# Four of a mixer's norms summed over the channel chunks by eight matmuls of ones each, one product per row in a norm's last part, and new durations in the planner

### What is the reference?

```python
def rmsnorm(x, g):
    xf = x.astype(jnp.float32)
    y = xf * lax.rsqrt(jnp.mean(xf * xf, axis=-1, keepdims=True) + EPS)
    return (y * g.astype(jnp.float32)).astype(x.dtype)

def norm_modulate(x, g, shift, scale):
    return rmsnorm(x, g) * (1 + scale) + shift

# D_MODEL 1024, D_FF 2816, BATCH 4, SEQ 4096, CTX_LEN 256, DEPTH 2
for l in range(DEPTH):
    h = h + 0.5 * mx[:, 2] * swiglu(norm_modulate(h, norm_ffn1[l], mx[:, 0], mx[:, 1]), ...)
    hc = ...                                   # the context tokens, the same
    n = norm_modulate(h, norm_mix[l], mx[:, 3], mx[:, 4])
    nc = norm_modulate(hc, norm_mix[l], mc[3], mc[4])
    kc, vc = context_kv(nc, w_in[l])
    h = h + mx[:, 5] * mix_latent(n, kc, vc, ...)   # pooling mixer and windowed attention
    ...
    h = h + 0.5 * mx[:, 8] * swiglu(norm_modulate(h, norm_ffn2[l], mx[:, 6], mx[:, 7]), ...)
return rmsnorm(h, norm_final)
```

### Which lines change?

- `rstd_pe_steps` is new. For four norms of each mixer (tiles 4, 1, 2 and 3) the squares are written as bf16 and eight matmuls of ones, one for each chunk, add them up in one PSUM bank, held from the first to the Ln. There are no adds on VectorE. Tiles 4 and 1 square on ScalarE as before; tiles 2 and 3 now square on VectorE instead of GpSimd.
- `apply_steps` multiplies a row of a tile once over all its columns; only the scale and shift is done by ranges.
- In the planner, the durations of ScalarE's affine, VectorE's and GpSimd's operations, of a DMA issue and the latency after an operation are changed, and the cost of a table switch is added once the candidate is chosen instead of before.
- The norms of tiles 2 and 3 are made after `gring[0] = [6, 7]`, as before their matmuls took a bank of that pair.

```diff
--- before.py
+++ after.py
@@ -114,22 +114,20 @@
     def op(self, eng, fn, reads=(), writes=(), n=512, cost="", order=(), acq=()):
         table = None
         if eng == "act":
-            dur = 0.18 + n / 1200.0 + (0.1 if cost == "affine" else 0.0)
+            dur = 0.18 + n / 1200.0 + (0.2 if cost == "affine" else 0.0)
             table = cost if cost in ("silu", "ln") else None
         elif eng == "dve":
-            dur = 0.08 + n / 1000.0 if cost == "psum" else 0.06 + n / 1100.0
-            if cost == "bf":
-                dur = 0.06 + n / 1500.0
+            dur = 0.13 + n / 1400.0 if cost == "bf" else 0.18 + n / 1000.0
         else:
-            dur = 0.1 + n / 470.0
-        self.recs.append(Rec(eng, "op", fn, reads, writes, order, dur, 0.12, table, None, 0, acq))
+            dur = 0.15 + n / 430.0
+        self.recs.append(Rec(eng, "op", fn, reads, writes, order, dur, 0.15, table, None, 0, acq))
 
     def mm(self, pairs, reads, writes, dur, acq=(), order=()):
 
         self.recs.append(Rec("pe", "mm", pairs, reads, writes, order, dur, 0.35, None, None, 0, acq))
 
     def dma(self, eng, name, out, in_, reads=(), writes=(), nbytes=4096, order=(), acq=()):
-        dur = 0.55 if eng == "pool" else 0.1
+        dur = 0.55
         self.recs.append(Rec(eng, "dma", (out, in_), reads, writes, order, dur, 0.1, None, name, nbytes, acq))
 
 
@@ -229,8 +227,6 @@
                     if t is None:
                         continue
                     t = max(t, ready[i], teng[e])
-                    if r.table and table[0] != r.table:
-                        t += 1.28
                     cand.append((t, i, got))
                     if tmin is None or t < tmin:
                         tmin = t
@@ -238,6 +234,8 @@
                     continue
                 lim = tmin + self.SLACK[e]
                 t, i, got = min((c for c in cand if c[0] <= lim), key=lambda c: c[1])
+                if recs[i].table and table[0] != recs[i].table:
+                    t += 1.28
                 if pick is None or t < pick[0]:
                     pick = (t, i, got, e)
             assert pick is not None, (low, recs[low].eng, recs[low].kind, recs[low].name)
@@ -497,6 +495,7 @@
         gTt = [at_x(37120, BF16, [NJ, 512]), at_x(59648, BF16, [NJ, 512]), at_x(82176, BF16, [NJ, 256])]
         wo_s = [at_x(93440 + 5632 * i, BF16, [NJ, 128]) for i in range(2)]
         scb = [T(A, sq[i].off, BF16, [D]) for i in range(2)]
+        sqb = [T(A, sq[i // 2].off + 1024 * (i % 2), BF16, [512]) for i in range(4)]
         cbf = T(A, acc.off, F32, [D])
         assert accb.off == acc.off + 2048 and rstd.off == accb.off + 1024
         nset = [(acc, accb, rstd), (at_x(104704, F32, [512]), at_x(106752, BF16, [512]), at_x(107776, F32, [512])),
@@ -684,26 +683,50 @@
 
             return [lambda k=k: step(k) for k in range(8)] + [fin]
 
+        def rstd_pe_steps(c0, n, sq_eng):
+
+            bk = gbank()
+            b, r = bk.v(0, 0, n), rstd.at(slice(0, n))
+
+            def step(k):
+                h = hT.at(k, slice(c0, c0 + n))
+                o = sqb[cnt["sq"] % 4].at(slice(0, n))
+                cnt["sq"] += 1
+                if sq_eng == "act":
+                    S.op("act", lambda e: e.activation(o.ap, h.ap, AF.Square), reads=[h], writes=[o], n=n)
+                else:
+                    S.op(sq_eng, lambda e: e.tensor_tensor(o.ap, h.ap, h.ap, ALU.mult), reads=[h], writes=[o], n=n)
+                S.mm(lambda: [(b.ap, ones.ap, o.ap, k == 0, k == 7)], reads=[ones.at(), o], writes=[b], dur=mmt(n), order=[r] if k == 0 else ())
+
+            def fin():
+                S.op("act", lambda e: e.activation(r.ap, b.ap, AF.Ln, bias=epsb.ap[:, 0:1], scale=1.0 / D),
+                     reads=[b, epsb.at()], writes=[r], n=n, cost="ln")
+                S.op("act", lambda e: e.activation(r.ap, r.ap, AF.Exp, scale=-0.5), reads=[r], writes=[r], n=n, cost="ln")
+
+            return [lambda k=k: step(k) for k in range(8)] + [fin]
+
         def apply_steps(c0, n, i_norm, dst, eng="dve", ns=0, split=False):
             par = curp["par"]
             rstd = nset[ns][2]
             modraw, Amod = modraw_l[par], Amod_l[par]
             sh0 = 3 * i_norm * 8
 
-            def step(k, a, m, t):
-                off = a - c0
-                h, r, x, o = hT.at(k, slice(a, a + m)), rstd.at(slice(off, off + m)), tmp().v(m), dst(k, off, m)
-                S.op("pool" if split and k % 2 else eng, lambda e: e.tensor_tensor(x.ap, h.ap, r.ap, ALU.mult),
-                     reads=[h, r], writes=[x], n=m, order=[o])
-                mr, am = modraw.at(slice(sh0, sh0 + 8)), Amod.at(i_norm)
-                if split and k % 2:
-                    S.op("dve", lambda e: e.tensor_scalar(o.ap, x.ap, am.ap[:, k, t:t + 1], mr.ap[:, k, t:t + 1], ALU.mult, ALU.add),
-                         reads=[x, mr, am], writes=[o], n=m)
-                else:
-                    S.op("act", lambda e: e.activation(o.ap, x.ap, AF.Identity, bias=mr.ap[:, k, t:t + 1],
-                                                       scale=am.ap[:, k, t:t + 1]), reads=[x, mr, am], writes=[o], n=m, cost="affine")
-
-            return [lambda k=k, a=a, m=m, t=t: step(k, a, m, t) for k in range(8) for (a, m, t) in colset_ranges(c0, n)]
+            def step(k):
+                x, r, h = tmp(), rstd.at(slice(0, n)), hT.at(k, slice(c0, c0 + n))
+                xv = x.v(n)
+                ranges = [(a - c0, m, t, dst(k, a - c0, m)) for (a, m, t) in colset_ranges(c0, n)]
+                S.op("pool" if split and k % 2 else eng, lambda e: e.tensor_tensor(xv.ap, h.ap, r.ap, ALU.mult),
+                     reads=[h, r], writes=[xv], n=n, order=[y[3] for y in ranges])
+                for (off, m, t, o) in ranges:
+                    mr, am = modraw.at(sh0 + k, slice(t, t + 1)), Amod.at(i_norm, k, slice(t, t + 1))
+                    if split and k % 2:
+                        S.op("dve", lambda e, off=off, m=m, mr=mr, am=am, o=o: e.tensor_scalar(
+                            o.ap, xv.ap[:, off:off + m], am.ap, mr.ap, ALU.mult, ALU.add), reads=[xv, mr, am], writes=[o], n=m)
+                    else:
+                        S.op("act", lambda e, off=off, m=m, mr=mr, am=am, o=o: e.activation(
+                            o.ap, xv.ap[:, off:off + m], AF.Identity, bias=mr.ap, scale=am.ap), reads=[xv, mr, am], writes=[o], n=m, cost="affine")
+
+            return [lambda k=k: step(k) for k in range(8)]
 
         def norm_steps(c0, n, i_norm, dst, eng="dve", sq_eng="act", add_eng="dve", ns=0, split=False):
             return rstd_steps(c0, n, sq_eng, add_eng, ns) + apply_steps(c0, n, i_norm, dst, eng, ns, split)
@@ -853,8 +876,11 @@
                 v = cst.at(i, slice(0, n))
                 S.dma("sp", "cs%d" % i, v.ap, t[:, c0:c0 + n], writes=[v], nbytes=512 * n)
 
-        def a_norm(c0, n, nT, **kw):
-            return norm_steps(c0, n, 1, lambda k, o2, m: nT.at(k, slice(o2, o2 + m)), **kw)
+        def a_norm(c0, n, nT, pe=None):
+            dst = lambda k, o2, m: nT.at(k, slice(o2, o2 + m))
+            if pe:
+                return rstd_pe_steps(c0, n, pe) + apply_steps(c0, n, 1, dst)
+            return norm_steps(c0, n, 1, dst)
 
         def mix_head(l):
 
@@ -975,14 +1001,15 @@
             s2 = a_steps(1024, 512, 512, range(8, 12), nT1)
             s3 = a_steps(1536, 512, 512, range(12, 16), nT0)
             s3 += [lambda: pool_step(15)] + ([] if last else [lambda: pool_step(16)])
-            n1 = a_norm(512, 512, nT0)
-            n2 = a_norm(1024, 512, nT1, sq_eng="pool")
-            n3 = a_norm(1536, 512, nT0, sq_eng="pool")
-            interleave(s0, a_norm(t4[0], t4[1], nT1) + n1[:9])
+            n4 = a_norm(t4[0], t4[1], nT1, pe="act")
+            n1 = a_norm(512, 512, nT0, pe="act")
+            interleave(s0, n4 + n1[:9])
             cs_load(*t4)
             interleave(s4, n1[9:])
             cs_load(512, 512)
             gring[0] = [6, 7]
+            n2 = a_norm(1024, 512, nT1, pe="dve")
+            n3 = a_norm(1536, 512, nT0, pe="dve")
 
 
             blocks = list(range(16)) + ([] if last else [16, 17, 18])
```

### What did one profiled run look like?

One profiled execution on the slowest core, in us unless ns is written; L12 is line 12 of the kernel. 1 busy time (PEld: TensorE's weight loads), 2 busy tenths in 40 slices (PEclk: granted clock), 3 DMA queues, 4 the chain that ended last, 5 costly groups with the idle time before them and its releaser, 6 DMA issues.

```text
span 2758.5 us, 43664 instructions; the slowest of 8 cores (2747.7 to 2758.5 us)
## 1 busy us (share of the span) xinstructions
PE 2603.2 (94%) x15354; PEld 1354.1 (49%) x15354; DVE 1302.2 (47%) x2302; ACT 894.3 (32%) x1481; POOL 391.1 (14%) x540
## 2 busy tenths in 40 slices
PE   1989999998899999999999999999978999999996
PEld 0445555554343455555555555555543344446664
DVE  3573379225856698249443223322267562133324
ACT  3323222104577413121333112211147662123211
POOL 3110011001730021002000000000044300000000
PEclk9999999999999999999999999999999999999998
DMA  8783368441002297339632433253510214443723
GB/s 169 156 132 70 69 104 136 75 89 23 24 14 53 54 146 129 70 74 150 105 66 45 83 62 57 45 91 70 99 26 9 58 30 69 77 76 69 146 50 100
DMA packets 74254, 218.56 MB, mean 79 GB/s; under 512 B 8756, under 2 KB 12340, under 8 KB 73528
## 3 DMA queue, kind: packets, MB, share of 16 engines
q0 software_dynamic: 57600, 186.93, 40.2%
q1 hardware_dynamic: 16440, 28.83, 3.4%
HBM read 394.26 MB, written 8.39 MB: 146 GB/s over the span
## 4 chain that ended last, share of the span: by engine, by line
PE 85%; DVE 5%; issue 4%; DMA 3%; ACT 2%; POOL 0%; DVEq 0%; ACTq 0%; SPq 0%; POOLq 0%
PE ps L353 77%; PE ps L351 8%; DMA arena<-xT 2%; DVE arena L696 1%; DVE arena L675 1%; ACT arena L703 1%; DMA outT<-arena 0%; DVE arena L640 0%; ACT arena L1010 0%; DVE arena L1040 0%; DMA arena<-wab 0%; ACT arena L1038 0%; DVE arena L700 0%; DVE arena L1125 0%; DVE arena L887 0%
## 5 line engine op out<-in xcount | busy, mean ns | idle before, releaser
L353 PE MATMUL ps<-arena 128*128 128x512 bf16 (+6 forms) x13519 | 2531.6, 337 | 97.5 <-DMA arena<-wmod 17.6
L353 PEld LDWEIGHTS ps<-arena 128*128 128x128 bf16 (+2 forms) x13519 | 1221.9, 98 | 1221.1 <-issue 226.1
L351 PE MATMUL ps<-arena 128*128 128x512 bf16 (+5 forms) x1835 | 619.5, 349 | 40.8 <-DVE arena L675 34.5
L759 DVE TENSOR_TENSOR arena<-arena,ps 128x512 bf16<-128x512 f32 (+2 forms) x506 | 292.9, 582 | 725.6 <-PE ps L351 678.5
L757 ACT ACTIVATE arena<-ps 128x512 f32<-128x512 f32 (+2 forms) x506 | 258.4, 512 | 1030.7 <-PE ps L351 814.6
L716 DVE SCALAR_TENSOR_TENSOR arena<-ps,arena 128x512 f32<-128x512 f32 (+3 forms) x296 | 176.3, 608 | 417.1 <-PE ps L351 416.2
L640 DVE SCALAR_TENSOR_TENSOR arena<-arena 128x1024 bf16<-128x1024 bf16 x256 | 312.6, 1223 | 27.5 <-ACT arena L624 10.6
L670 ACT ACTIVATE arena<-arena 128x512 f32<-128x512 f32 (+3 forms) x272 | 148.5, 555 | 470.8 <-DVE arena L716 353.4
L351 PEld LDWEIGHTS ps<-arena 128*128 128x128 bf16 (+2 forms) x1835 | 178.8, 99 | 166.0 <-issue 51.9
L361 POOL DMA_DIRECT2D arena<-wab x176 | 93.1, 531 | 1021.3 <-PE ps L351 1017.2
L675 DVE TENSOR_TENSOR arena<-arena 128x512 f32<-128x512 f32 (+6 forms) x266 | 175.6, 662 | 105.5 <-ACT arena L670 83.3
(11 more groups left out here) (39 smaller groups left out, 334.8 us busy)
## 6 DMA issues: line engine op xcount, KB each, us to landing
arena<-wab POOLq DMA_DIRECT2D x176, 512.0 KB, 5.5
arena<-wo POOLq DMA_DIRECT2D x64, 704.0 KB, 6.4
arena<-wmodT POOLq DMA_DIRECT2D x128, 256.0 KB, 5.7
outT<-arena SPq DMA_DIRECT2D x24, 256.0 KB, 2.8
arena<-xT SPq DMA_DIRECT2D x2, 2560.0 KB, 21.3
arena<-win POOLq DMA_DIRECT2D x8, 640.0 KB, 12.0
arena<-xT SPq DMA_DIRECT2D x2, 2048.0 KB, 29.4
arena<-wmod POOLq DMA_DIRECT2D x16, 256.0 KB, 21.2
```

What stands on the lines that cost most here:

```text
L351: self.ops["pe"].append(lambda e, o=o, l=l, r=r, st=st, sp=sp: e.matmul(o, l, r, start=st, stop=sp).then_inc(h, 1))
L353: self.ops["pe"].append(lambda e, o=o, l=l, r=r, st=st, sp=sp: e.matmul(o, l, r, start=st, stop=sp))
L759: S.op("dve", lambda e, b=bs[1], sa=sa, g=g: e.tensor_tensor(g.ap, sa.ap, b.ap, ALU.mult), reads=[sa, bs[1]], writes=[g], n=n, cost="psum")
```

### How long did it take before?

| what | value |
|---|---|
| median of 3 runs | 2764.15 us (2760.69 to 2764.8) |
| the profiled execution's own time | 2760.1 us |
| span of its slowest core | 2758.5 us (cores 2747.7 to 2758.5) |
| PE busy | 2603.2 us, 94% |
| DVE busy | 1302.2 us, 47% |
| ACT busy | 894.3 us, 32% |
| POOL busy | 391.1 us, 14% |

### Did it help?

Change in run time: -0.74%.

The changed kernel took 2741.57 us, median of 4 runs (2740.34 to 2745.31), beside 2762.42 us for the kernel before in the same comparison: ratio 0.9926, 95% interval 0.9909 to 0.9943, so 20.9 us faster, about 0.75%. The prediction said 2752 us, 12 us faster; the time lies inside its range, and the gain is 1.7 times the one forecast.

A forecast was written before the change was run, and what follows sets the result against it. TensorE was taken to bound the kernel almost everywhere, but to wait on VectorE at the mixers' beginnings. The terms -18 + 6 + 2 - 2 summed to -12 us, giving 2752 us, between 2738 and 2767.

The forecast's parts named there:

- The place: Beginnings of the two mixers: TensorE waits there while VectorE is busy 16.7 to 19.5 us of 20; the gain was expected there.
- The clock's 2 us: TensorE's granted clock of 0.66 and 0.83 after the idle gaps should give back 2 us.
- About 9 us of each mixer's time, 18 in all: Mixers' beginnings: VectorE nearly the only limit, so 10 us less work a mixer saves about 9 us each, 18 in all.
- The price: Mixers' beginnings: each of the 14 adds taken from VectorE counted at 0.66 us, 9.3 us a mixer.
- about even: Tiles 2 and 3: squares replace adds on VectorE at about equal cost.
- matmuls beside attention: Half of the 56 added matmuls lie where TensorE is nearly full and cost 6 us.
- the held PSUM bank: Beside attention, each sum holds one of only two banks for eight squares, some 5 us; put at 2 us in all.
- The rival: Tiles 2 and 3: ordered matmuls of ones behind squares and one projection bank left stall TensorE; 2775 us, slower 0.14.

### Why was the prediction right, and where it was not?

**The main cause.** The launch got 20.9 us shorter, and a core's span (mean over the cores, which all numbers below compare) 18.7 us. Of these, 11.6 lie in the second mixer (323.0 to 311.4 us), 4.3 before the first mixer and only 2.4 in the first mixer with the FFN behind it. In the second mixer TensorE's idle time fell from 29.6 to 14.8 us, while one wait, for VectorE's copy of a projection out of PSUM (L914 before, L940 after), fell from 10.3 to 0.6. On core 4, at 2020 to 2160 us, first the kernel before, then the one with the planner's lines of the change alone (where the copy is L912), then the changed one (line, engine waited for: us in all, times, longest):

```profile
PE ps L353 <- DVE arena L914: 10.6, 5, 5.9
```

```profile
PE ps L351 <- DVE arena L912: 1.1, 2, 0.9
```

```profile
PE ps L351 <- DVE arena L940: 0.6, 1, 0.6
```

With the norms by matmuls and one product per row but the old durations it is 3.6 us. So two parts of the change take most of it away, each by itself: the planner's lines alone gave 15.2 us of core span (the new durations and latency without the table rule 15.6), the norms by matmuls with one product per row alone 13.8, both together 18.7. Other waits change too: with the planner's lines alone some grew, and the idle time of the second mixer fell to 23.5 us only, with the other part alone to 17.2. Within the second part it is the norms of tiles 2 and 3: putting them back (squares on GpSimd, adds on VectorE) cost 11.7 of the 13.8 us with the old planner, and 7.7 of the 18.7 with the new one.

How the longest of these waits, 5.9 us, comes about can be read in the kernel before, core 4, TensorE, then VectorE, then GpSimd:

```profile
2041.23 0.75 PE L353 MATMUL ps<-arena 128*128 128x128 bf16 x11 [5.93 <-DVE arena L914]
```

```profile
2035.71 0.89 DVE L696 TENSOR_TENSOR arena<-arena 128x256 f32<-128x256 f32 x1
2036.52 1.52 DVE L675 TENSOR_TENSOR arena<-arena 128x512 f32<-128x512 f32 x1
2037.96 2.52 DVE L696 TENSOR_TENSOR arena<-arena 128x128 f32<-128x128 f32 x2
2040.41 0.68 DVE L914 CAST arena<-ps 128x512 bf16<-128x512 f32 x1
2041.01 0.70 DVE L696 TENSOR_TENSOR arena<-arena 128x128 f32<-128x128 f32 x2
```

```profile
2036.27 1.22 POOL L672 TENSOR_TENSOR arena<-arena 128x512 f32<-128x512 f32 x1
2037.45 1.70 POOL L890 TENSOR_TENSOR arena<-arena 128x512 bf16<-128x512 f32 x1
2039.12 1.08 POOL L672 TENSOR_TENSOR arena<-arena 128x512 f32<-128x512 f32 x1
```

TensorE's last matmul before the wait ended at 2035.30, and the copy of 0.68 us came at 2040.41, behind an add and short products of norms. Beside GpSimd's squares and rotation two products of 128 columns took 2.52 us, at 2041.01 two such took 0.70; the last section has the reason. What of the 7.7 to 11.7 us is GpSimd's squares, and what the adds behind them and the two buffers for squares (four of half the size in the new norms), was not run apart.

**The place was right in the main.** The prediction looked for the gain where TensorE is idle beside full side engines, at the mixers' heads, and not in the FFNs. At 2020 to 2160 us of core 4 TensorE's idle time fell from 25.5 us (140 less 114.5 busy) to 9.9. The first mixer gave little, though, and the start, of which the prediction doesn't speak, gave 2.5 us, all by the planner's lines (67.9 us with them alone, 71.3 before, 71.2 with the other part alone).

**The clock's 2 us were too few.** TensorE's granted clock was at the lower of its two levels (1.2 instead of 2.4 GHz) for 76.1 us of a core before and for 53.8 after, mean over the cores; with the planner's lines alone it stayed at 76.3. The 56 new matmuls of 0.216 us make 12.1 us, and TensorE's busy time grew by 6.0 only. By these two numbers some 6 us came back, an estimate. It is not so in every piece: the lowest 20 us piece at the second head went from 0.67 to 0.74 on core 4.

**"About 9 us of each mixer's time, 18 in all" for the 14 adds taken from VectorE: wrong.** This step failed. It took an engine that is 83 to 98% busy, in pieces of 20 us, for the limit. To the kernel with the norms by matmuls and the old durations, 14 unused adds were put back on VectorE in each mixer: it lost nothing (mean core span 2737.4 us, 2737.5 without), and with 14 that wait for the squares 1.2 us or less. Taking the adds away by summing tiles 4 and 1 with matmuls gave nothing with the old planner (2.1 us faster than the kernel before, where one product per row alone gave 4.5) and 5.0 us with the new. VectorE had work in its queue that nobody waited for; what was late was a short copy behind other work in order. The price was rough too: 0.66 us is the mean over adds of all widths, those of 512 columns took 0.76.

**Tiles 2 and 3: the mis-sized term.** The prediction called VectorE's share "about even" and put these norms at a loss of 8 us, 6 for matmuls beside attention and 2 for the held PSUM bank, less a little from the rotations. Measured they gain 7.7 us (11.7 with the old planner). The squares on GpSimd cost more than their 1.28 us each: they stand in GpSimd's queue among the rotations' two steps of 1.3 to 1.4 us, which attention waits for, and they slow VectorE. The first shows with the old planner, where a wait of TensorE of 4.5 us for a rotation's last step goes with them. With the new durations the second weighs more: with tiles 2 and 3 put back, TensorE waits 5.4 us at once for a step of attention that takes VectorE 0.68 us and stands behind an add and six products of norms, the first two of which took 2.92 us beside GpSimd's squares. From the kernel before to the changed one, TensorE's waits for GpSimd in the second mixer did not shrink (2.9 us both, mean over the cores), so GpSimd's own lateness is not what the whole change took away there. Three kinds of VectorE instructions of the kernel before at the second mixer's head (2020 to 2160 us, core 4; count, busy us and mean ns, idle before):

```profile
L696 DVE TENSOR_TENSOR arena<-arena 128x512 f32<-128x512 f32 (+2 forms) x40 | 28.7, 752 | 1.5 <-ACT arena L703 0.9 <-POOL arena L890 0.6
L675 DVE TENSOR_TENSOR arena<-arena 128x512 f32<-128x512 f32 (+2 forms) x22 | 22.8, 1037 | 4.0 <-ACT arena L670 2.0 <-POOL arena L672 1.0 <-DVE arena L675 0.7
L1014 DVE TENSOR_TENSOR arena<-arena 128x1024 bf16<-128x1024 bf16 x17 | 16.3, 960 | 9.5 <-ACT arena L1010 9.3
```

and of the changed kernel, with the squares (L698) in place of the adds:

```profile
L718 DVE TENSOR_TENSOR arena<-arena 128x512 f32<-128x512 f32 (+1 forms) x32 | 24.2, 795 | 1.7 <-ACT arena L726 1.5
...
L1041 DVE TENSOR_TENSOR arena<-arena 128x1024 bf16<-128x1024 bf16 x20 | 17.0, 849 | 10.0 <-ACT arena L1037 9.9
...
L698 DVE TENSOR_TENSOR arena<-arena 128x512 bf16<-128x512 f32 x16 | 12.3, 806 | 2.0 <-PE ps L349 2.0
```

Before, 79 such instructions took 67.8 us, 858 ns each; after, 68 took 53.5 us, 787 ns each. The adds took 1037 ns there, against 760 ns of the 512-column ones over the whole kernel.

**The planner's new durations, which the prediction gave no gain and only a wider range: wrong.** All of the planner's lines with no other change gave 15.2 us, and without the new place of the table switch 15.6. The durations are closer to the trace. For 512 columns of float32 VectorE's went from 0.53 to 0.69 us and ScalarE's scale and shift from 0.71 to 0.81; in the kernel before they took, by shape:

```profile
L675 DVE TENSOR_TENSOR arena<-arena 128x512 f32<-128x512 f32 x162 | 123.1, 760 | 76.1 <-ACT arena L670 64.2 <-DVE arena L675 8.2 <-POOL arena L672 2.6
L703 ACT ACTIVATE arena<-arena 128x512 bf16<-128x512 f32 x152 | 115.0, 808 | 42.3 <-DVE arena L696 41.7 <-DVE arena L595 0.2
```

On top of the norms by matmuls they gave 4.9 us more (18.7 less 13.8). That they gain because they are truer, and not because any other order would have been better than the old one, is not shown: only this one set was tried.

**One product per row** was counted as a fraction of a microsecond. It gave 4.5 us alone with the old planner and cost 9.2 with the new durations and the old norms. Its work is the same in both; only the order differs. Of the same kind is a loss inside the changed kernel: just after the first mixer TensorE waits 6.4 us for the Silu of the conditioning vector (slowest core) or 3.4 to 4.2 us for FFN weights (the other seven), where before and with the norms by matmuls and the old planner the longest is 1.7 us. It comes with the new place of the table switch: with all of the planner's lines alone there is such a wait of 3.7 us, with the durations alone there is none for weights and the longest is 2.7.

**The rival** (2775 us, TensorE stalled behind each square of tiles 2 and 3) did not come: TensorE's waits for those squares (L698) come to 3.5 us in the whole kernel, 4 of them.

So that the time lies near the forecast is in good part luck, two errors against each other: 18 us put on the adds of tiles 4 and 1 that are worth 0 to 5, and nothing on the planner and a loss on tiles 2 and 3, which were worth 15 and 8 to 12, overlapping.

### What carries over to other kernels?

A high busy share of a side engine doesn't make it the limit: here VectorE went from 69 to 94% of a stretch with unused adds, and the time did not move. Adding such work tests the amount, though, not the order. Ask first on which instruction the limiting engine's longest waits end, and what stands before that one in its queue; here it was a copy of 0.68 us, and the wait of 5.9 us stood in the trace of the kernel before. Parts of a change that remove the same waits don't add up, and their worth depends on the rest (here +4.5 and -9.2 us for one edit), so measure each with and without the other. Where a static plan fixes the order, try durations closer to what the trace shows under load; that alone was worth 15 us here.

### What did the runs show of the hardware?

A VectorE instruction of 512 columns with both inputs in SBUF takes about twice as long, 1.45 instead of 0.68 us, when it meets one of GpSimd. The kernel before, core 4, VectorE and then GpSimd from 2056 us (start, us, what):

```profile
2056.70 1.45 DVE L696 TENSOR_TENSOR arena<-arena 128x512 f32<-128x512 f32 x1 [0.61 <-POOL arena L890]
2058.07 0.55 DVE L888 TENSOR_TENSOR arena<-ps,arena 128x384 f32<-128x384 f32 x1
...
2060.92 1.48 DVE L675 TENSOR_TENSOR arena<-arena 128x512 f32<-128x512 f32 x1
2062.32 0.68 DVE L696 TENSOR_TENSOR arena<-arena 128x512 f32<-128x512 f32 x1
```

```profile
2056.55 1.04 POOL L672 TENSOR_TENSOR arena<-arena 128x512 f32<-128x512 f32 x1
2057.55 1.45 POOL L889 TENSOR_TENSOR arena<-arena 128x384 f32<-128x384 f32 x1
2058.97 1.48 POOL L672 TENSOR_TENSOR arena<-arena 128x512 f32<-128x512 f32 x1
2060.41 1.44 POOL L890 TENSOR_TENSOR arena<-arena 128x384 bf16<-128x384 f32 x1
```

The same product of 512 columns takes 0.68 us at 2062.32, begun with GpSimd idle, and 1.45 at 2056.70, begun while GpSimd had a square running. That square ends at 2057.59 and the product at 2058.15, 0.56 us later; the add of 2060.92 ends at 2062.40, 0.55 us after GpSimd's L890 at 2061.85. So VectorE did not share, it waited for GpSimd's instruction to end. With one input in PSUM (L888) it isn't stretched: at 384 columns 0.55 us at 2058.07 with GpSimd busy, and all 18 of that line at the head lie between 0.546 and 0.686 us. The Trainium skill, "SBUF — State Buffer", section "SBUF: two separate sides", states that VectorE with two SBUF inputs and a GpSimd instruction that reads SBUF share a port pair as an exclusive lock, whoever starts first keeping it for the whole instruction. The trace agrees; the 0.68 and 1.45 us are this trace's. GpSimd pays as well: its square takes 1.04 us at 2056.55 and 1.48 at 2058.97, beside VectorE's products. So an instruction moved to GpSimd was not taken off VectorE whole, and neither set of the planner's durations knows of it.
